# Turning cached keys on VectorE during the FFNs and keeping them in HBM, in a two-layer decoder step

**Profiler page.** One profiled execution on the slowest core, in us unless ns is written; L12 is line 12 of the kernel. 1 busy time (PEld: TensorE's weight loads), 2 busy tenths in 40 slices (PEclk: granted clock), 3 DMA queues, 4 the chain that ended last, 5 costly groups with the idle time before them and its releaser, 6 DMA issues.

```text
span 1405.1 us, 27974 instructions
## 1 busy us (share of the span) xinstructions
PE 1381.3 (98%) x11063; PEld 1302.6 (93%) x11063; DVE 899.9 (64%) x1508; ACT 735.0 (52%) x1210; POOL 182.6 (13%) x333
## 2 busy tenths in 40 slices
PE   7999999999999999999999999999999999999998
PEld 6999999977878999999999999999788799999998
DVE  5666544669995866663367665346899858756542
ACT  4544343489866554443355444346887665444441
POOL 1020000323262110000000000012333510000000
PEclk9999999999999999999999999999999999999999
DMA  9475455567798595545555554564868895555541
GB/s 245 144 209 150 143 147 157 159 197 229 216 317 262 145 255 150 149 142 150 153 132 151 150 150 139 152 181 139 250 207 252 286 255 155 150 150 148 149 139 50
DMA packets 391558, 249.47 MB, mean 178 GB/s; under 512 B 16513, under 2 KB 379638, under 8 KB 391428
## 3 DMA queue, kind: packets, MB, share of 16 engines
q1 hardware_dynamic: 375602, 204.94, 51.2%
q0 software_dynamic: 15520, 42.62, 9.6%
q10 hardware_dynamic: 306, 0.13, 0.1%
HBM read 242.10 MB, written 5.53 MB: 176 GB/s over the span
## 4 chain that ended last, share of the span: by engine, by line
PE 92%; ACT 2%; DVE 2%; issue 1%; DMA 1%; SPq 0%; POOL 0%; POOLq 0%; DVEq 0%; ACTq 0%
PE bank L605 24%; PE bank L607 24%; PE bank L606 24%; PE bank L763 2%; PE bank L988 2%; PE bank L641 2%; PE bank L645 2%; PE bank L642 2%; PE bank L892 2%; PE bank L1065 1%; ACT kT L1411 1%; DMA raw<-in_ffn_w_gate 1%; PE bank L845 1%; PE bank L969 1%; PE bank L1183 1%
## 5 line engine op out<-in xcount | busy, mean ns | idle before, releaser
L1617 DVE TENSOR_TENSOR w_l<-raw,w_h 128x1024 fp32r<-128x1024 f32 (+1 forms) x332 | 395.6, 1197 | 290.7 <-ACT w_h L1239 290.3
L605 PE MATMUL bank<-hh,w_h 128*128 128x320 f32 x1632 | 513.0, 314 | 0.0
L607 PE MATMUL bank<-hh,w_l 128*128 128x320 f32 x1632 | 504.2, 309 | 0.0
L606 PE MATMUL bank<-hl,w_h 128*128 128x320 f32 x1632 | 504.1, 309 | 0.0
L1239 ACT ACTIVATE w_h<-raw 128x1024 fp32r<-128x1024 f32 (+1 forms) x332 | 332.5, 1030 | 141.2 <-DMA raw<-in_ffn_w_down 100.1
L605 PEld LDWEIGHTS bank<-hh,w_h 128*128 128x128 f32 x1632 | 306.3, 188 | 12.5 <-issue 7.8
L606 PEld LDWEIGHTS bank<-hl,w_h 128*128 128x128 f32 x1632 | 306.5, 188 | 0.6
L607 PEld LDWEIGHTS bank<-hh,w_l 128*128 128x128 f32 x1632 | 306.4, 188 | 0.0
L605 PE MATMUL bank<-guh,w_h 128*128 128x320 f32 x704 | 217.7, 309 | 0.0
L607 PE MATMUL bank<-guh,w_l 128*128 128x320 f32 x704 | 217.3, 309 | 0.0
L606 PE MATMUL bank<-gul,w_h 128*128 128x320 f32 x704 | 217.3, 309 | 0.0
(11 more groups left out here) (295 smaller groups left out, 1581.4 us busy)
## 6 DMA issues: line engine op xcount, KB each, us to landing
raw<-in_ffn_w_gate SPq DMA_DIRECT2D x88, 512.0 KB, 3.9
raw<-in_ffn_w_up SPq DMA_DIRECT2D x88, 512.0 KB, 3.9
raw<-in_ffn_w_down SPq DMA_DIRECT2D x64, 448.0 KB, 3.7
raw<-in_w_in SPq DMA_DIRECT2D x44, 512.0 KB, 3.9
raw<-in_ffn_w_down SPq DMA_DIRECT2D x32, 512.0 KB, 4.0
kpg<-in_cache_sb_k SPq DMA_DIRECT2D x112, 128.0 KB, 3.3
kpg<-in_cache_sb_k POOLq DMA_DIRECT2D x112, 128.0 KB, 2.6
raw<-in_w_out SPq DMA_DIRECT2D x16, 512.0 KB, 6.9
```

What stands on the lines that cost most here:

```text
L605: pe.matmul(out, w_h[:, slot, k, :], rhs_h[:, k0 + k, :], start=first, stop=False)
L606: pe.matmul(out, w_h[:, slot, k, :], rhs_l[:, k0 + k, :], start=False, stop=False)
L607: last = pe.matmul(out, w_l[:, slot, k, :], rhs_h[:, k0 + k, :], start=False, stop=end)
L1617: V(dve.tensor_tensor(w_l[:, slot, 0:n, :], raw[:, slot, 0:n, :], w_h[:, slot, 0:n, :].bitcast(F32), ALU.subtract), sm["w_lo"])
```

**Starting point.**

| | us |
|---|---|
| median of 3 runs | 1405.34 |
| lowest and highest run | 1405.33 and 1407.3 |
| the profiled execution's own time | 1406.77 |
| its span from first to last instruction | 1405.1 |
| PE, DVE, ACT, POOL busy | 1381.3, 899.9, 735.0, 182.6 |

**Reference program.**

```python
def half_ffn(x, g_pre, g_post, w_gate, w_up, w_down):
    h = rms_norm(x, g_pre)
    f = (jax.nn.silu(h @ w_gate) * (h @ w_up)) @ w_down
    return x + 0.5 * rms_norm(f, g_post)

def mixer(h, past_k, past_v, s0, buf, past_len, p):
    z = h @ p['w_in']                    # q, k, v, gates of all three groups: 2832 columns
    ...                                  # gated linear attention -> o_gla
    k_all = jnp.concatenate([past_k, k_new], axis=1)
    v_all = jnp.concatenate([past_v, v_new], axis=1)
    o_sb = stick_breaking(q_sb, k_all, v_all, p['sb_bias'], q_pos, k_pos)
    u = a * jax.nn.sigmoid(gate)         # causal depthwise convolution of 31 taps -> y
    ...
    return concat(o_gla, o_sb, y) @ p['w_out'], ...

def stick_breaking(...):                 # one block of queries
    z = jnp.einsum('bqhd,bkhd->bhqk', qblk, kf) * scale + bf
    log_1mb = jnp.where(mask, jax.nn.log_sigmoid(-z), 0.0)
    tail = lax.cumsum(log_1mb, axis=3, reverse=True) - log_1mb
    w = jnp.where(mask, jnp.exp(jax.nn.log_sigmoid(z) + tail), 0.0)
    return jnp.einsum('bhqk,bkhd->bqhd', w, vf)

past_k = cache_sb_k[l][page_table].reshape(DB, past_len, SB_HEADS, SB_DIM)   # pages of 128 positions x 256
```

**Change tried.** Of layer 1 all eight iterations, of layer 0 the last four (`TURNED = (4, 0)`) get their keys another way. During three FFNs (both of layer 0, the first of layer 1) POOL loads the four pages of one batch and iteration as quarters of 32 rows into `kn_`, DVE transposes all 32 x 32 blocks in one instruction into `kx_` (`stage_keys`, 16 in each of these FFNs, 48 in all), and POOL stores the result into a tensor in HBM, `turned_keys`. Two buffers each. In the mixer SP loads an iteration's turned keys by four DMAs of 512 KB straight to the place where the scores read them (`keys_staged`, `kU`), and PE makes eight products of 512 columns (`scores_staged`), in layer 1 alternately in banks 4 and 2. The other four iterations of layer 0 go as before, one half per unit.

```diff
+TURNED = (4, 0)
+TURNS = ({7: (0,), 8: (1,), ... 15: (8,)}, {})
+SCORES_AT = ({16: 4, 18: 5, 20: 6, 21: 7}, {9: 0, 10: 1, 12: 2, 13: 3, 15: 4, 17: 5, 19: 6, 21: 7})
-KEYS_EARLY = ((0,), (0, 1))
+KEYS_EARLY = ((0,), ())
...
+    turned_keys = nc.dram_tensor("turned_keys", [L, ITS, G, P, 2, 4, P], F32, kind="Internal").ap()
...
+                def keys_staged(it):                                    # SP
+                    if it < 2:
+                        sp_.wait_ge(sm["w_used"], U + U_IN + 4)
+                    elif it < TURNED[l] + 2:
+                        sp_.wait_ge(*at("kt_turned" if it % 2 == 0 else "kt_used", (8 if it % 2 == 0 else 2) * TURNED[l]))
+                    else:
+                        sp_.wait_ge(*at("kt_used", scored(l, it - 2)))
+                    for b in range(G):
+                        g = unit_of(l, it, b)
+                        sp_.wait_ge(sm[f"kx_stored{g % 2}"], 64 * (g // 2 + 1))
+                        sp_.dma_start(kU[l][it % 2][:, b], turned_keys[l, it, b].rearrange("p a n s -> p a (n s)")).then_inc(sm[f"ks_loaded{it % 2}"], 16)
...
+                def load_rows(g):                                       # POOL
+                    i = g - unit_of(l, TURNED[l], 0)
+                    if g >= 2:
+                        pool.wait_ge(sm["kx_turned"], g - 1)
+                    page_ids(pool, ids, TURNED[l] + i // G, (i % G,))
+                    for n in range(4):
+                        pool.dma_start(kn_[32 * n:32 * n + 32, g % 2], quarter(pool, ids[n], ins["cache_sb_k"], l)).then_inc(sm[f"kn_loaded{g % 2}"], 16)
+                def store_turned(g):
+                    i = g - unit_of(l, TURNED[l], 0)
+                    pool.wait_ge(sm["kx_turned"], g + 1)
+                    for n in range(4):
+                        pool.dma_start(turned_keys[l, TURNED[l] + i // G, i % G, :, :, n, :].rearrange("(r p) a s -> p a r s", p=32),
+                                       kx_[32 * n:32 * n + 32, g % 2].rearrange("p (a r) s -> p a r s", a=2)).then_inc(sm[f"kx_stored{g % 2}"], 16)
...
+                for g in range(first, min(first + 2, stop)):
+                    load_rows(g)
+                for g in range(first, stop):
+                    store_turned(g)
+                    if g + 2 < stop:
+                        load_rows(g + 2)
+                all_stored(pool, l)
...                                                                     # then layer 0's kpz loads, as before
+                    for p_ in range(2):                                 # PE, scores_staged(it)
+                        for b in range(G):
+                            last = pe.matmul(score_bank(l, it)[32 * b:32 * b + 32, :], qb[:, p_, c0:c0 + 32], kU[l][it % 2][:, b, p_, :],
+                                             start=(p_ == 0), stop=(p_ == 1), skip_group_check=True)
...
+                    if l:                                               # ACT, place_scores
+                        A(nsa(s_[1][:, :], score_bank(l, it)[:, :], ACT.Relu, bias=bq[:, :]))
...
+            def stage_keys(k2, units):                                  # DVE
+                stop = (unit_of(0, ITS, 0), unit_of(0, ITS, 0) + 16, unit_of(1, ITS, 0), 0)[k2]
+                for _ in range(units):
+                    g = staged[0]
+                    if g >= stop:
+                        return
+                    dve.wait_ge(sm[f"kn_loaded{g % 2}"], 64 * (g // 2 + 1))
+                    if g >= 2:
+                        dve.wait_ge(sm[f"kx_stored{g % 2}"], 64 * (g // 2))
+                    V(dve.transpose(kx_[:, g % 2].rearrange("p c (j s) -> p j c s", s=32), kn_[:, g % 2].rearrange("p j (c d) -> p j c d", d=32)), sm["kx_turned"])
+                    staged[0] += 1
...
                         V(dve.tensor_tensor(gul[:, 2 * i + t, :], gt[:, t, :], guh[:, 2 * i + t, :].bitcast(F32), ALU.subtract), sm["gu_lo"])
+                        if i >= (1 if k2 else 3) and (t == 0 or k2 == 0 and i >= 8):
+                            stage_keys(k2, 1)
...
+                    if n < KD - 2:                                      # in the down projection, once for each n
+                        stage_keys(k2, 1)
...
                 def conv(k):
-                    V.settle()
+                    if k == 0:
+                        V.settle()
...
                             else:
+                                dve.wait_ge(*tapped[c, n])
                                 V(dve.scalar_tensor_tensor(out, x, par("conv_w", 2 * k + c), out, ALU.mult, ALU.add),
...
+                            tapped[c, n] = V.last
...
                 def log_weights(it):
-                    V(dve.scalar_tensor_tensor(t_[:, :], z, 0.0, t_[:, :], ALU.max, ALU.add))
+                    if l == 0:
+                        V(dve.scalar_tensor_tensor(t_[:, :], z, 0.0, t_[:, :], ALU.max, ALU.add))
...
+                    if l:
+                        V(dve.tensor_tensor_scan(s[:, ::-1], s_[1][:, ::-1], t_[:, ::-1], later, ALU.add, ALU.add))
...
                 def values(it):                                         # SP; POOL alike
-                            if it == 0:
+                            if it < 2 and TURNED[l] < ITS:
+                                sp_.wait_ge(*at("kt_used", scored(l, ITS - 2 + it)))
+                            elif it == 0:
                                 sp_.wait_ge(*at("kt_turned", 57 + 2 * b + half))
```

More of the change, by code:

```diff
@@ L359, in page, with quarter, all_stored, score_bank @@
         return cache[l:l + 1, bass.ds(eng.snap(reg, min_val=0, max_val=cache.shape[1] - 1), 1)].rearrange("l n p h d -> p (l n h) d")
+    def quarter(eng, reg, cache, l):
+        return cache[l:l + 1, bass.ds(eng.snap(reg, min_val=0, max_val=cache.shape[1] - 1), 1)].rearrange("l n (j p) h d -> p (l n j) (h d)", p=32)
+    def all_stored(eng, l):
+        if TURNED[l] < ITS:
+            for half in range(2):
+                eng.wait_ge(sm[f"kx_stored{half}"], 64 * (unit_of(l, ITS - 1, G - 1) + 1) // 2)
+    def score_bank(l, it):
+        return bank[4 if it < TURNED[l] else SCORE_BANK[it % 2]]
     def half_keys(keys, b):
@@ L444, in values @@
                             for n in (2 * half, 2 * half + 1):
-                                sp_.dma_start(heads(vpg[l][it % 2][:, b, n, :]), page(sp_, ids[4 * b + n], ins["cache_sb_v"], l)).then_inc(sm[f"vs_loaded{it % 2}{half}"], 16)
+                                sp_.dma_start(heads(vpg[l][it % 2][:, b, n, :]), page(sp_, ids[4 * b + n], ins["cache_sb_v"], l)).then_inc(sm[f"{'vs' if half else 'ks'}_loaded{it % 2}"], 16)
                 for m in range(8):
                     load_in(m)
-                sp_.wait_ge(sm["pages_loaded"], 32)
-                keys(2)
-                keys(3)
+                sp_.wait_ge(sm["const_loaded"], 48)
+                if TURNED[l]:
+                    keys(2)
+                    keys(3)
+                else:
+                    keys_staged(0)
+                    keys_staged(1)
                 load_in(8)
@@ L455, in _ @@
                     load_in(m + 3)
-                    for h in range(4, 2 * ITS):
+                    for h in range(4, 2 * TURNED[l]):
                         if SLOT_OF[h - 2] == m:
                             keys(h)
+                    for it in range(max(TURNED[l], 2), ITS):
+                        if m == (SCORED[l][it - 2] if it - 2 >= TURNED[l] else SLOT_OF[2 * TURNED[l] - 1] + it % 2):
+                            keys_staged(it)
                 for it in range(ITS):
@@ L523, in _ @@
-                pool.wait_ge(sm["pages_loaded"], 32)
-                page_ids(pool, ids, 0, range(G))
-                for h in range(2):
-                    for b in range(G):
-                        for j in range(2):
-                            pool.dma_start(heads(kpz[:, h, b, j, :]), page(pool, ids[4 * b + 2 * h + j], ins["cache_sb_k"], l)).then_inc(sm["kz_loaded"], 16)
+                    pool.wait_ge(so, 80 * l)
+                    pool.wait_ge(sm["conv_out"], 48 * l)
+                else:
+                    pool.wait_ge(sm["w_used"], 8)
@@ new lines, in _ @@
+                pool.wait_ge(sm["const_loaded"], 48)
+                first, stop = unit_of(l, TURNED[l], 0), unit_of(l, ITS, 0)
+                for g in range(first, min(first + 2, stop)):
[5 more added lines that the diff above has]
+                all_stored(pool, l)
+                if TURNED[l]:
+                    page_ids(pool, ids, 0, range(G))
+                    for h in range(2):
+                        for b in range(G):
+                            for j in range(2):
+                                pool.dma_start(heads(kpz[:, h, b, j, :]), page(pool, ids[4 * b + 2 * h + j], ins["cache_sb_k"], l)).then_inc(sm["kz_loaded"], 16)
@@ L557, in _ @@
                 for h in range(2, 2 * ITS):
[L558 removed]
+                    if h < 2 * TURNED[l]:
+                        keys(h)
                     if h == 8:
@@ L1443, in _ @@
```

(16 more changed lines are left out.)

142 lines of the change are left out of this document (89 added, 53 removed).

**Outcome.** Run time went down by 0.82%.

| | us |
|---|---|
| changed kernel, median of 4 runs | 1394.80 (1393.84 to 1395.5) |
| kernel before, median of 4 runs | 1406.15 (1405.33 to 1407.3) |
| ratio, with its 95% interval | 0.9918 [0.9904, 0.9931] |
| span of the profiled execution, before and after | 1405.1 and 1392.2 |

A forecast was written before the change was run, and what follows sets the result against it. The prediction took TensorE and VectorE as both full at 1020 to 1110 us, VectorE the floor there. Layer 1's 16.5 plus layer 0's 5.5 less 2.5 gave 19.5 us off, 1386 us; range 1380 to 1391, wider 1377 to 1399.

The forecast's parts named there:

- a tap's wait: Mixer convolutions: each shortened tap wait saves VectorE 0.12 us, 2.9 us for about 24 taps behind 1020 us.
- the max-and-add: Layer 1's log_weights: VectorE sheds 0.72 us per iteration, five of them behind 1020 us making 3.6 us.
- the idle early turns: Four transpose groups at two FFN ends, where TensorE waits for normalisation anyway: removing them is worth nothing.
- rival 4: FFN staging: key round trip too slow at 25 us, 28 us come through, 1414 us; chance 0.05.
- late weights in layer 1: Layer 1's mixer: w_in queued behind key loads delays w_h and log_weights, costing 2 us.
- Rival 1: Mixers: VectorE is no floor, so TensorE's groups come off whole, 34 us, 1371 us; chance 0.08.
- Rival 2: Mixers: the 4 MB key burst delays w_in, 8 to 12 us lost, 1394 us; chance 0.16.
- Rival 3: Mixers before 1020: ScalarE and VectorE keep the pace, only VectorE's shed work counts, 10 off, 1395 to 1397; chance 0.11.
- layer 0, 5.5 us forecast: Layer 0's mixer: 5.5 to 6 us less before 332 us, nothing behind it where VectorE is full.
- Layer 1: 16.5 less 2 forecast: Layer 1's mixer: 10 us off before 1020, 6.5 us behind it, less 2 us for late weights.
- The entries: 0 forecast: Mixer and FFN entries without early turns: wait 1.28 us longer, product at the same time, worth nothing.
- Rival 5: Two entries: TensorE idling 2.7 us could drop the clock, 1.7 us each, 1389 us; counted inside the forecast's 0.58.

The follow-up runs named there:

- run 6: Kernel before with only the shortened convolution-tap waits of the change added: 1405.39 us, ratio 0.9993.
- run 5: Changed kernel with layer 1's max-and-add put back on VectorE and ScalarE's Relu removed: 1396.98 us, ratio 0.9935.
- run 7: Changed kernel with Relu on ScalarE and the two-operand scan in layer 0 too: 1390.95 us, ratio 0.9893.
- run 9: Changed kernel with both the old tap waits and layer 1's max-and-add put back: 1402.43 us, ratio 0.9973.
- run 1: Changed kernel with each convolution tap again waiting for the last instruction of the tap before: 1398.93 us, ratio 0.9942.
- Run 4: Changed kernel with only layer 1 staged, layer 0's keys all turned in its mixer as before: 1395.29 us, ratio 0.9918.
- run 11: Run 10's version with layer 0's scores and log_weights of iterations 4 and 5 at units 17 and 19: 1390.96 us, ratio 0.9885.
- run 2: Changed kernel with 48 useless transposes on TensorE at the entry of layer 1's mixer: 1393.83 us.
- run 10: Changed kernel plus layer 0 Relu and two-operand scan, useless transposes at both entries, layer 1's second-iteration keys behind w_in's units 8 and 9: 1390.17 us, ratio 0.9893.
- run 12: Run 10's version with the first 16 taps of layer 1's sample columns made by GpSimd: 1386.54 us, ratio 0.986.
- run 8: Changed kernel with all sample-column taps of layer 1's convolution made by GpSimd instead of VectorE: 1401.13 us, ratio 0.9963.

**Why the prediction was off by 8 us.**

**Held.** The FFNs' length; the price of the transpose (1238 ns) and of a tap's wait (2.9 us for some 23 taps, run 6), less so that of the max-and-add (4.1 to 4.3 us for seven where the rows gave 5.0, runs 5, 7 and 9); the idle early turns as such; rival 4 (no wait for staging); late weights in layer 1 (1.9 us for one w_in, 2 forecast, and none for w_in in layer 0). Rival 1 is refuted for the changed kernel by runs 1, 5 and 9. The measured time, 1394.8, is the number of rivals 2 (1394) and 3 (1395 to 1397). Rival 2's mechanism isn't there: w_h waited for w_in once, for 1.9 us. Rival 3 has layer 0 about right and is too strict in layer 1, where it counts only what VectorE sheds (9.6 us) and idle time went away too. That the forecast's wide range holds the measured time says little for its terms.

**The term that was mis-sized most: layer 0, 5.5 us forecast, 0.5 measured (0.3 to 2.2 in the profiles with this code).** "Before 332 us ... PE is the later one: 5.5 to 6 us less. But that log_weights comes back behind 332 ... Nothing there." The first half was right, even low: 7.9 us were gained by unit 16. The second half counted only VectorE's work. With one more log_weights behind unit 13, those of iterations 3 and 4 stand in neighbouring units (15 and 16), TensorE waits 2.4 and 2.7 us for att behind them and 3.2 ahead of khat, and while it waits, ScalarE's split of the next weights stands behind scores that TensorE has not made, so VectorE idles in its turn (3.4 us at 365). The idle time that the prediction spent before 332 was not gone, it came later: 8.7 before, 9.0 after. What a fall of the clock at 418 us adds is 1.3 us or more: the profiles without it kept 1.8 and 2.2. Run 4 shows that the medians give the staging here nothing; run 7 that less work of VectorE does help there; run 11 that the placing moves the wait rather than removes it.

**Layer 1: 16.5 less 2 forecast, 12.4 measured behind the entry.** VectorE is the floor from about unit 9 on, not from 1020 us. The forecast let the first 45 us shrink to 35, with TensorE, ScalarE and VectorE all near 33; by unit 14 the gain was 6.5, not 10. Of the 11.3 us that TensorE was ahead in unit 13, 4.3 went into one wait for gk, which VectorE reached when its own queue allowed. The stretch can't be shorter than VectorE's 88.2 us and is 90.0. The forecast took 9.6 us of VectorE's work (3.1 and 6.5) and 6.9 of its idle time off the 135 us up to 1110; the stretch, which ends at 1080 and holds seven of the eight max-and-adds and 23 taps, lost 7.6 of work and 5.6 of idle time.

**The entries: 0 forecast, 1.3 measured.** The prediction called the early turns worth nothing, since a wait takes their place. The wait did (2.54 for 1.41 us), but at half clock the products behind it cost 1.3. Rival 5 had this, with 1.7 each and inside the range; run 2 shows it. The Trainium skill's page TensorE: Matmul & The Clock Gate (section on the HAM clock gate) says that idling throttles the array. Of 17 such waits 14 agree, three had no fall, and the falls at 418 and 1084 us came without a wait of TensorE.

Together, in the two profiles: -0.5 in layer 0, -12.4 and +1.3 in layer 1, -1.3 at the start, make the 12.9 us between the spans.

**What to carry to other kernels.**

Two engines that are both full in step have one price for both: in layer 1's stretch relieving VectorE's taps alone gave 0.8 us, relieving TensorE and ScalarE alone half of the gain (6.4), everything together 13.2. Before crediting freed time of one engine, add up the other one's work over the same stretch, start to start and without waits: that sum plus 0.8 to 2.3 us was the stretch's length in layer 1 of every version with staged keys up to run 9. It is a floor and not a forecast: in runs 10 to 12 a late weight inside the stretch made it the sum plus 4 to 5.5 us. And work that fills a wait of TensorE may be worth keeping, though it is "free": without it the wait is longer and the clock may fall behind it.

**What the runs showed of the hardware.**

- The profiles of nine kernels show 17 waits of 2.54 us at an entry, each behind an FFN's products at full rate; behind 14 of them the granted clock fell to its lower level, and 1.1 to 2.1 us were lost. Behind 16 waits of 1.40 us of the same kind, in 14 profiles, it never fell, nor behind the seven entries filled with transposes. What decides in the three exceptions is open.
- In the tails of the mixers, where TensorE does small products, the clock fell in some executions of the same layer 0 code (the changed kernel and run 5, at 418 and 419 us) and not in others (runs 2 and 8); the mixer then kept 0.3 to 0.5 us instead of 1.8 to 2.2. Medians of the kernel before moved between 1405.55 and 1406.94 us from group to group; such falls may be why; no run isolates it.
- A fall inside a stretch that VectorE bounds cost nothing that can be seen: the one at 1009 us left VectorE without a gap.
- GpSimd took 781 ns for a multiplication on 128x64 and 596 for an addition (means of 60), where VectorE's tap of that size, both in one, lets the next start after 196 ns. VectorE's taps of 256 columns went from 477 to 526 ns beside it, and w_l, which reads and writes 128x1024, from 1217 to 1270 (run 8).
